# Starting the first attention inside the input projection, with sixteen half-unit fillers

## The chip, the cores and the metric

The kernel runs on one core of one Trainium2 chip. Its engines are TensorE (PE, with its weight loads shown apart as PEld), VectorE (DVE), ScalarE (ACT), GpSimd (POOL) and SyncE (SP), which here issues the loads of weights. Each engine takes its own instructions in the order of the program and waits on semaphores that others raise. The metric is the device time of one execution in microseconds; smaller is better.

## The reference, cut to what matters

The program computes two transformer blocks on 256 tokens of width 1024. The change lies in the first mixer of the first block:

```python
h = rmsnorm(x, g_mix[l])
proj = h @ w_in[l]                      # 1024 x 7936
q_d, k_d, v_d, q_s, k_s, v_s, gate_d, gate_s = split_cols(proj, IN_WIDTHS)
# widths 1536, 1536, 1536, 1024, 128, 128, 1024, 1024
y_dil = dilated_attention(q_d, k_d, v_d)        # 3 groups x 8 heads, merged by one softmax
y_swa = swa_sink_attention(q_s, k_s, v_s, sinks) # 16 query heads, 2 key heads, window 128
mixed = sigmoid(gate_d) * (y_dil @ w_br_dil[l]) + sigmoid(gate_s) * (y_swa @ w_br_swa[l])
x = x + mixed @ w_out[l]
```

A mixture of 32 experts follows, and then the second block (a latent attention, a linear recurrence, two cross attentions, two gated feed-forwards). None of these is edited.

## The kernel before, in words

Weights come in units of 1 MB: 1024 rows by 256 columns. w_in has 31 of them. In the order of the columns, units 0 to 5 give the dilated queries, 6 to 11 the keys, 12 to 17 the values, 18 to 21 the sliding-window queries, 22 its keys and values, and 23 to 30 the gates. Unit 12, 14 and 16 hold the values of heads 0 to 3 of the three groups, 13, 15 and 17 those of heads 4 to 7.

Each unit passes through four engines. SP loads it into one of six raw buffers (`load`, L543 for all of them), and waits for that until the low part of the unit six places before is made. ACT copies it to a high part (`hi`, L1680), DVE subtracts and keeps the low part (`lo`, L2377), each in one of three buffers, so `hi` and `lo` of unit u wait until PE has used unit u - 3. PE multiplies three products (high x high, high x low, low x high), which makes 48 matmuls per unit. DVE or ACT then takes the result out of one of two PSUM banks in turn (`lin_bank`, `lin_evac`). ACT and DVE both have a helper `ahead(u)`: it makes every high (or low) part up to unit u + 2 that is not made yet. Where `ahead` stands in the order of an engine decides when that part is made.

The first attention has 32 steps, 16 of the dilated kind and 16 of the sliding window, taken in 16 pairs (`attend_two` on each engine, `steps_a`). Within pair p, for its steps 2p and 2p + 1, the engines' orders are:

- PE (L953): the scores of pair p + 1 (`score_two`, L924), the transposes of step 2p (`turn`, L874), a filler, the transposes of step 2p + 1, a filler, the products with the values (`mix_two`, L947).
- DVE (L2609): `probs(2p)` and `probs(2p + 1)`, which scale the exponentials (last instruction L2568 or L2576); the copy of a finished output (L2615); `bias_max` of the next two steps (L2542 to L2557); and then `between(2p)` and `between(2p + 1)`.
- ACT (L1813): `copy_turned` of both steps (L1795, L1798), `exps` of the next two steps (L1776, L1780, L1784), then `between(2p)` and `between(2p + 1)`.

So `turn(2p + 2)` on PE waits for `probs(2p + 2)` on DVE, `probs` for `exps` on ACT, `exps` for its place behind `copy_turned(2p + 1)`, and that for `turn(2p + 1)` on PE. In dilated pairs with even p each step reads 128 keys, with odd p 256 keys; in a sliding-window pair the first step reads 128 and the second 256.

Before the change the units 0 to 22 all run ahead of the attention, then two matmuls swap the halves of the window keys (L1275, L1276; kswap), then the attention starts. The eight gate units fill its 32 steps by quarters (`fourth_unit`, L711 to L713). In `between`, ACT calls `ahead` at steps 4k + 1 and DVE at steps 4k + 3, so that in the attention each unit's high part is made in pair 2k and its low part in pair 2k + 1:

```python
            def gates_out(a):           # ACT
                if a % 4 == 1:
                    ahead(u)
...
            def gates_ahead(a):         # DVE
                if a % 4 == 3:
                    ahead(u_in[23 + a // 4])
```

After the attention the branch products follow (`u_br`, L693 and on), whose odd units need the sliding-window output split into high and low parts on ACT and DVE (L1695, L2390).

Of the kernel before, what the change touches and what calls it, by code (L numbers as in the profile page):

```python
# [28 lines left out]
P = 128  # L29
# [88 lines left out]
def build(nc, t, out):  # L118

    with ExitStack() as ctx:  # L120
# [198 lines left out]
        def cut(w, kc, step, n=None):  # L319

            v = kview(w)
            n = n or w.shape[-1]
            first = len(units)
            for a in range(0, n, step):
                b = min(a + step, n)
                units.append((v[:, :, a:b], kc, b - a))
            return range(first, len(units))

        u_in = cut(t["w_in"][0], DC, 256)
        u_br = []  # L330
        wd_, ws_ = kview(t["w_br_dil"][0]), kview(t["w_br_swa"][0])
        for a in range(0, D, 256):
# [65 lines left out]
        def wview(buf, u, kc, n):  # L398
            return buf[u % HL][:, 0:kc * n].rearrange("p (k n) -> p k n", k=kc)
# [272 lines left out]
        def _(pe):  # L672
# [8 lines left out]
            def weights_in(u, i=None, step=6):  # L681
                high_in(u, i, step)
                low_in(u, i, step)
# [33 lines left out]
            def lin_bank():  # L717
                m = st["lin"]
                st["lin"] += 1
                if m >= 2:  # L720
                    pe.wait_ge(lin_evac[m % 2], m // 2)
                return ps[:, 6 + m % 2, :].rearrange("p (c t) -> p c t", c=2)
# [130 lines left out]
            def all_out():  # L853

                for b in range(2):
                    pe.wait_ge(lin_evac[b], (st["lin"] + 1 - b) // 2)
# [53 lines left out]
            def score_two(p):  # L910

                two = steps_a[2 * p:2 * p + 2]
                if p >= 1:
                    pe.wait_ge(att_biased, 2 * p)
                if two[0]["kind"] == "dil":
                    turns = ((0, 2), (1, 0), (0, 0), (1, 1), (0, 1), (1, 2))
                else:
                    turns = ((0, 0), (0, 1), (1, 0), (1, 1))
                shared = two[0]["kind"] == "dil" and two[0]["nk"] > P
                for n, (a, g) in enumerate(turns):  # L920
                    q, k = two[a]["scores"][g][0]
                    if n == 5 and shared:
                        pe.wait_ge(third_scored, st["third"])
                    mm = nc.tensor.matmul(score_bank(two[a], g), q, k, start=True, stop=True)  # L924
                    if n == 0 and shared:
                        st["third"] += 1
                        mm.then_inc(third_scored, 1)
                mm.then_inc(att_scored, 2)
# [21 lines left out]
                if two[1]["last"]:  # L950
                    st["y"] += 1

            def attend_two(PT, between):  # L953
                n = len(steps_a) // 2
                score_two(0)
                for p in range(n):
                    if p + 1 < n:
                        score_two(p + 1)
                    for a in (2 * p, 2 * p + 1):
                        turn(a, steps_a[a])  # L960
                        between(a)
                    mix_two(p, PT)
                st["step"] += len(steps_a)

# [284 lines left out]
            for u in u_in[1:12]:  # L1249
                feature_unit(u)  # L1250
                if u == u_in[2]:
                    pe.wait_ge(consts_landed, 48)
                    rstd_column(1, 5)
            for u in u_in[12:18]:
                token_unit(u)
            for u in u_in[18:22]:
                feature_unit(u)

            u = u_in[22]
            weights_in(u)  # L1260
            o = lin_bank()
            wh, wl = wview(whi, u, DC, 256), wview(wlo, u, DC, 256)
            triple(o[:, 0, :], [(wh[:, k, 0:P], wl[:, k, 0:P], xh[:, k, :], xl[:, k, :]) for k in range(DC)])
            for tt in range(2):
                for k in range(DC):
                    h, l = xh[:, k, tt * P:tt * P + P], xl[:, k, tt * P:tt * P + P]
                    oo = o[:, 1, tt * P:tt * P + P]
                    nc.tensor.matmul(oo, h, wh[:, k, P:256], start=k == 0, stop=False)
                    nc.tensor.matmul(oo, l, wh[:, k, P:256], start=False, stop=False)
                    mm = nc.tensor.matmul(oo, h, wl[:, k, P:256], start=False, stop=k == DC - 1)  # L1270
            mm.then_inc(unit_used, 1)

            all_out()
            pe.wait_ge(consts_landed, 48)
            nc.tensor.matmul(ps[0:HD, 5, 0:T], ident[:, HD:P], ks[:, 0, :], start=True, stop=True)  # L1275
            nc.tensor.matmul(ps[HD:P, 5, 0:T], ident[:, 0:HD], ks[:, 0, :], start=True,  # L1276
                             stop=True).then_inc(kswap_mm, 1)
            pe.wait_ge(kswap_or_early_there, 1)

            def gates_between(a):  # L1280
                fourth_unit(u_in[23 + a // 4], a % 4)

            attend_two(PT_first, gates_between)

            split_in()
            for u in u_br:
# [383 lines left out]
        def _(act):  # L1670
# [141 lines left out]

            def attend_two(PT, between):  # L1813
                n = len(steps_a)
                exps(0, steps_a[0])
                exps(1, steps_a[1])
                for s in range(0, n, 2):
                    copy_turned(s, steps_a[s], PT)
                    copy_turned(s + 1, steps_a[s + 1], PT)
                    if s + 2 < n:  # L1820
                        exps(s + 2, steps_a[s + 2])
                        exps(s + 3, steps_a[s + 3])
                    between(s)
                    between(s + 1)
                st["step"] += n
# [219 lines left out]
            st["hi"] = 2  # L2045
            root()
            stage(u_in[0:12])
            stage(u_in[12:18], lambda a: vd[:, :, a * 256:(a + 1) * 256])
            stage(u_in[18:23])

            def gates_out(a):
                k = a // 4
                if a == 22:
                    split_high(qd[:, 0:4, :], ah[:])
                u = u_in[23 + k]
                if a % 4 == 1:
                    ahead(u)
                if a % 4 == 3:
                    evac(u, st["lin"], sg[:, 2 * k:2 * k + 2, :])
                    st["lin"] += 1  # L2060

            attend_two(PT_first, gates_out)
            split_highs(qs, u_in[-1] + 1)
            for k, u in enumerate(u_br):
                for half in range(2):
# [295 lines left out]
        def _(dve):  # L2361
# [247 lines left out]
            def attend_two(y_of, between):  # L2609
                n = len(steps_a)  # L2610

                def out(s):
                    if steps_a[s]["last"]:
                        dve.wait_ge(att_mixed, s + 1)
                        v.tensor_copy(y_of(st["y"], 1)[:, 0, :], ps[:, 4, 0:T]).then_inc(att_out, 1)  # L2615
                        st["y"] += 1

                bias_max(0, steps_a[0])
                bias_max(1, steps_a[1])
                for s in range(0, n, 2):  # L2620
                    probs(s, steps_a[s])
                    probs(s + 1, steps_a[s + 1])
                    if s:
                        out(s - 1)
                    if s + 2 < n:
                        bias_max(s + 2, steps_a[s + 2])
                        bias_max(s + 3, steps_a[s + 3])
                    between(s)
                    between(s + 1)
                out(n - 1)  # L2630
                dve.wait_ge(att_out, st["y"])
                st["step"] += n
# [265 lines left out]
            column(1, 5)  # L2898
            stage(u_in[4:6], lambda a: qd[:, 8 + 2 * a:10 + 2 * a, :])
            stage(u_in[6:12], lambda a: kd[:, 2 * a:2 * a + 2, :])  # L2900
            stage(u_in[12:18], lambda a: vd[:, :, a * 256:(a + 1) * 256], tokens=True)
            stage(u_in[18:22], lambda a: qs[:, 2 * a:2 * a + 2, :])
            ahead(u_in[22])
            dve.wait_ge(unit_used, u_in[22] + 1)
            v.tensor_tensor(ks[:, 0, :], bank(22)[:, 0, :], rstd[:], ALU.mult)
            for tt in range(2):
                last = v.tensor_scalar(vs[:, tt, :], bank(22)[:, 1, tt * P:tt * P + P], rcol[:, tt:tt + 1], None, ALU.mult)
            last.then_inc(lin_evac[0], 1)
            st["lin"] += 1
            dve.wait_ge(consts_landed, 48)  # L2910
            dve.wait_ge(kswap_mm, 1)
            v.tensor_copy(kswap[:, 0, :], ps[:, 5, 0:T]).then_inc(kswap_or_early_there, 1)

            def gates_ahead(a):
                if a == 21:
                    dve.wait_ge(att_out, 4)
                    dve.sem_inc(h_ready, 1)
                if a == 25:
                    split_low(qd[:, 0:4, :], ah[:], al[:])
                if a % 4 == 3:  # L2920
                    ahead(u_in[23 + a // 4])
                    st["lin"] += 1

            def y_a(k, w):
                return qd[:, k:k + w, :] if k < 4 else qs[:, k - 4:k - 4 + w, :]

            attend_two(y_a, gates_ahead)
            all_out()
            dve.sem_inc(h_ready, 4)
            split_lows(qs, u_in[-1] + 1)  # L2930
# [568 lines left out]
```

## Time and profile before

| what | us |
|---|---|
| median of 3 timed runs | 1700.78 (1700.65 to 1700.83) |
| profiled execution, first to last instruction (its span) | 1698.5 |
| difference of the two | 2.3 |
| PE / PEld / DVE / ACT busy in that span | 1633.7 / 1427.5 / 1331.4 / 1035.4 |

The profile shows one execution. Of this execution it gives the span and no other time, so the 2.3 us stand for what lies ahead of the first and behind the last instruction. Matmuls are pipelined, so a row's duration is longer than the distance to the next start. In rows of the timeline the columns are the start, the duration, engine, source line, operation, output <- inputs, the count, and in brackets how long the engine had been idle and what released it. PEclk is TensorE's granted clock as a share of 2.4 GHz.

### The profile page before, as it was taken

How to read it: one execution, taken by the hardware profiler on the slowest of the kernel's cores; microseconds unless marked ns; L12 is line 12 of the kernel's file. 1: busy time of each engine (PE TensorE's matmuls, PEld its weight loads, DVE VectorE, ACT ScalarE, POOL GpSimd, SP SyncE). 2: the span in 40 equal slices, each digit the busy share in tenths (PEclk: the TensorE clock that was granted, in tenths of full speed). 3: DMA queues.
4: the chain of work that ended last, by engine and by line, in shares of the span. 5: the costliest groups of instructions: out<-in, count | busy, mean ns of one | idle time of the engine just before them, and what ended most of it. 6: DMA issues, size and time to landing. Idle time of an engine off the chain costs nothing.

```text
span 1698.5 us, 27843 instructions
## 1 busy us (share of the span) xinstructions
PE 1633.7 (96%) x10558; PEld 1427.5 (84%) x10558; DVE 1331.4 (78%) x1522; ACT 1035.4 (61%) x1145; POOL 64.0 (4%) x58
## 2 busy tenths in 40 slices
PE   8999989999999999999998998999999999999998
PEld 7998879878877677777776987999999999998887
DVE  6546897874589999999996897778767979777776
ACT  4333676554678999999987554554444484453443
POOL 0000000000000000000003340000000020000000
PEclk9999999999999999999999999999999999999999
DMA  9663126085789999999999443446555455445550
GB/s 327 191 191 103 54 72 202 9 322 184 269 342 422 422 422 423 422 423 423 423 420 338 144 164 105 149 149 202 195 176 171 152 191 185 144 141 194 195 175 25
DMA packets 186669, 393.26 MB, mean 232 GB/s; under 512 B 6992, under 2 KB 151120, under 8 KB 162000
## 3 DMA queue, kind: packets, MB, share of 16 engines
q1 hardware_dynamic: 184496, 383.89, 61.8%
q0 software_dynamic: 2080, 8.10, 1.3%
q8 instruction: 63, 1.03, 0.2%
q14 instruction: 30, 0.25, 0.0%
HBM read 381.34 MB, written 10.62 MB: 231 GB/s over the span
## 4 chain that ended last, share of the span: by engine, by line
PE 58%; DMA 16%; DVE 14%; issue 6%; ACT 5%; SPq 0%; POOL 0%; DVEq 0%; ACTq 0%; POOLq 0%
DMA raw<-w_e_up_dram 13%; PE ps L979 9%; DVE wlo L2377 7%; PE ps L693 5%; PE ps L698 5%; PE ps L985 5%; PE ps L694 5%; PE ps L994 4%; PE ps L1165 3%; PE ps L1120 2%; PE ps L1114 2%; PE ps L1116 2%; ACT whi L1680 2%; PE ps L1036 1%; PE ps L1044 1%
## 5 line engine op out<-in xcount | busy, mean ns | idle before, releaser
L2377 DVE TENSOR_TENSOR wlo<-raw,whi 128x2048 fp32r<-128x2048 f32 (+2 forms) x358 | 811.6, 2279 | 167.4 <-ACT whi L1680 159.6
L1680 ACT ACTIVATE whi<-raw 128x2048 fp32r<-128x2048 f32 (+2 forms) x358 | 675.7, 1891 | 302.0 <-PE ps L985 113.8
L693 PE MATMUL ps<-xh,whi 128*128 128x256 f32 x672 | 166.2, 287 | 3.2 <-DVE xl L2390 2.0
L694 PE MATMUL ps<-xl,whi 128*128 128x256 f32 x672 | 163.9, 284 | 0.0
L1114 PE MATMUL ps<-whi,xh 128*128 128x512 f32 x528 | 160.3, 396 | 0.6 <-ACT whi L1680 0.6
L979 PE MATMUL ps<-xb,whi 128*128 128x512 f32 x672 | 160.2, 390 | 0.0
L1120 PE MATMUL ps<-wlo,xh 128*128 128x512 f32 x528 | 143.7, 396 | 3.2 <-DVE wlo L2377 3.2
L979 PEld LDWEIGHTS ps<-xb,whi 128*128 128x128 f32 x672 | 124.0, 188 | 24.4
L693 PEld LDWEIGHTS ps<-xh,whi 128*128 128x128 f32 x672 | 129.5, 193 | 4.3 <-issue 1.8
L694 PEld LDWEIGHTS ps<-xl,whi 128*128 128x128 f32 x672 | 129.4, 193 | 0.2
L1120 PEld LDWEIGHTS ps<-wlo,xh 128*128 128x128 f32 x528 | 97.0, 188 | 32.8 <-DVE wlo L2377 13.1
L1114 PEld LDWEIGHTS ps<-whi,xh 128*128 128x128 f32 x528 | 97.4, 188 | 21.3 <-ACT whi L1680 1.0
L985 PEld LDWEIGHTS ps<-xb,wlo 128*128 128x128 f32 x672 | 86.2, 191 | 3.3
L698 PE MATMUL ps<-xh,wlo 128*128 128x256 f32 x672 | 88.0, 283 | 0.0
L985 PE MATMUL ps<-xb,wlo 128*128 128x256 f32 x672 | 87.2, 283 | 0.0
L698 PEld LDWEIGHTS ps<-xh,wlo 128*128 128x128 f32 x672 | 83.9, 192 | 0.0
L1165 PE MATMUL ps<-whi,ah 128*64 128x512 f32 (+1 forms) x280 | 75.0, 393 | 5.9 <-issue 2.8
L1165 PE MATMUL ps<-wlo,ah 128*64 128x512 f32 (+1 forms) x280 | 76.0, 397 | 2.0 <-DVE wlo L2377 0.3
L1165 PE MATMUL ps<-whi,al 128*64 128x512 f32 (+1 forms) x280 | 74.6, 392 | 0.0
L1165 PEld LDWEIGHTS ps<-wlo,ah 128*64 128x64 f32 (+1 forms) x280 | 39.9, 150 | 31.5 <-DVE wlo L2377 13.9
L1165 PEld LDWEIGHTS ps<-whi,ah 128*64 128x64 f32 (+1 forms) x280 | 41.3, 149 | 28.7 <-issue 7.4
L1165 PEld LDWEIGHTS ps<-whi,al 128*64 128x64 f32 (+1 forms) x280 | 41.9, 150 | 22.3
(502 smaller groups left out, 3082.2 us busy)
## 6 DMA issues: line engine op xcount, KB each, us to landing
raw<-w_e_gate_dram SPq DMA_DIRECT2D x64, 1024.0 KB, 10.6
raw<-w_e_up_dram SPq DMA_DIRECT2D x64, 1024.0 KB, 10.7
raw<-w_e_down_dram SPq DMA_DIRECT2D x64, 1024.0 KB, 10.5
raw<-ffn_w_gate_up_dram SPq DMA_DIRECT2D x44, 1024.0 KB, 5.1
raw<-w_in_dram SPq DMA_DIRECT2D x30, 1024.0 KB, 5.6
raw<-ffn_w_down_dram SPq DMA_DIRECT2D x22, 1024.0 KB, 4.9
raw<-xa_w_kv_dram SPq DMA_DIRECT2D x16, 1024.0 KB, 5.5
raw<-xa_w_q_dram SPq DMA_DIRECT2D x8, 1024.0 KB, 5.3
```

Of the source, the lines that this page charges most:

```text
L693: nc.tensor.matmul(o[b], wh, h, start=b == 0 and a == 0, stop=False, skip_group_check=True)
L694: nc.tensor.matmul(o[b], wh, l, start=False, stop=False, skip_group_check=True)
L698: mm = nc.tensor.matmul(o[b], wl, h, start=False, stop=b == len(blocks) - 1 and a == len(parts) - 1, skip_group_check=True)
L979: nc.tensor.matmul(ps[:, bank + b, :], wh[:, k, b * P:b * P + P], xb[:, k, :, :].rearrange("p a t -> p (a t)"), start=k == 0, stop=False, ...
L985: mm = nc.tensor.matmul(ps[:, bank + b, 0:T], wl[:, k, b * P:b * P + P], xb_h[:, k, :], start=False, stop=k == DC - 1, skip_group_check=True)
L994: mm = nc.tensor.matmul(o, part[:, 2 * (j % 2) + k, (bank // 2) * P:(bank // 2) * P + P], weights[:, k, cols], start=begin and n == 0, sto ...
L1114: nc.tensor.matmul(o, h[:, k, :], wh[:, k, :], start=part == 0 and k == 0, stop=False)
L1116: nc.tensor.matmul(o, l[:, k, :], wh[:, k, :], start=False, stop=False)
L1120: mm = nc.tensor.matmul(ps[:, s % 2 + 2 * up, :], rows[s][0][:, k, :], wl[:, k, :], start=False, stop=part == 1 and k == 3)
L1165: mm = nc.tensor.matmul(o, src[s % 2][:, 2 * half + k, 0:w], weights[:, k, cols], start=start and k == 0, stop=stop and k == 1)
L1680: nc.scalar.activation(whi[u % HL][:, 0:n], raw[u % RAW][:, 0:n], ACT.Copy).then_inc(hi_ready, 1)
L2377: v.tensor_tensor(wlo[u % HL][:, 0:n], raw[u % RAW][:, 0:n], whi[u % HL][:, 0:n].bitcast(F32), ALU.subtract).then_inc(lo_ready, 1)
```

## The change

The units are stored and loaded in a new order. Places 0 to 12 are unchanged. Places 13 and 14 take units 14 and 16. The last sixteen places, 15 to 30, are the fillers: units 13, 15, 17, 22, 18, 19, 20, 21 and the gates 23 to 30. The first scores stand right behind unit 12; units 14 and 16 run between them and the rest of the attention. Each pair of steps then holds one whole filler unit, a half of it behind each `turn`. Waits are added on PE for the evacuation of values, queries and keys where they are first read (`evacuated`). The key swap moves to pair 5. The evacuation of filler k stands in `between` of pair k + 1. On both ACT and DVE `ahead` now stands in `between(2p + 1)` of every pair.

```diff
-        u_in = cut(t["w_in"][0], DC, 256)
+        fillers = (13, 15, 17, 22, 18, 19, 20, 21, *range(23, 31))
+        in_order = (*range(13), 14, 16, *fillers)
+        in_view = kview(t["w_in"][0])
+        for a in in_order:
+            units.append((in_view[:, :, a * 256:(a + 1) * 256], DC, 256))
+        u_in = [in_order.index(a) for a in range(len(in_order))]
...
-            def attend_two(PT, between):
+            def attend_two(PT, between, before_scores, before_mix):
                 n = len(steps_a) // 2
-                score_two(0)
                 for p in range(n):
                     if p + 1 < n:
+                        before_scores(p + 1)
                         score_two(p + 1)
                     for a in (2 * p, 2 * p + 1):
                         turn(a, steps_a[a])
                         between(a)
+                    before_mix(p)
                     mix_two(p, PT)
...
+            def evacuated(a):
+                m = u_in[a]
+                pe.wait_ge(lin_evac[m % 2], m // 2 + 1)
...
+            def fill(a):
+                n, half = fillers[a // 2], a % 2
+                if a == 10:
+                    evacuated(22)
+                    nc.tensor.matmul(ps[0:HD, 5, 0:T], ident[:, HD:P], ks[:, 0, :], start=True, stop=True)
+                    nc.tensor.matmul(ps[HD:P, 5, 0:T], ident[:, 0:HD], ks[:, 0, :], start=True,
+                                     stop=True).then_inc(kswap_mm, 1)
+                if n < 18:
+                    token_unit(u_in[n], half, 2)
+                elif n == 22:
+                    swa_keys(half)
+                else:
+                    feature_unit(u_in[n], half=half)
+            def before_scores(p):
+                if p == 7:
+                    pe.wait_ge(kswap_or_early_there, 1)
+                if p >= 8:
+                    evacuated(18 + (p - 8) // 2)
+            def before_mix(p):
+                for a in {0: (12, 14, 16), 4: (13, 15, 17), 8: (22,)}.get(p, ()):
+                    evacuated(a)
+            token_unit(u_in[12])
+            evacuated(10)
+            evacuated(11)
+            score_two(0)
+            token_unit(u_in[14])
+            token_unit(u_in[16])
+            attend_two(PT_first, fill, before_scores, before_mix)
...
@@ scalar
+            def fill_out(f):
+                n = fillers[f]
+                if n < 18:
+                    tokens_out(n)
+                elif n < 23:
+                    st["lin"] += 1
+                else:
+                    k = n - 23
+                    evac(u_in[n], st["lin"], sg[:, 2 * k:2 * k + 2, :])
+                    st["lin"] += 1
+            def between(a):
+                if a % 2 == 0 and a >= 2:
+                    fill_out(a // 2 - 1)
                 if a == 22:
                     split_high(qd[:, 0:4, :], ah[:])
-                u = u_in[23 + k]
-                if a % 4 == 1:
-                    ahead(u)
...
+                if a % 2 == 1:
+                    ahead(u_in[fillers[a // 2]])
+            ahead(u_in[12])
+            tokens_out(12)
+            ahead(u_in[14])
+            st["lin"] += 1
+            exps(0, steps_a[0])
+            exps(1, steps_a[1])
+            ahead(u_in[16])
+            tokens_out(16)
+            attend_two(PT_first, between)
+            fill_out(len(fillers) - 1)
...
@@ vector
+            def fill_out(f):
+                n = fillers[f]
+                if n == 22:
+                    swa_keys_out()
+                elif 18 <= n < 22:
+                    scaled_out(u_in[n], qs[:, 2 * (n - 18):2 * (n - 17), :])
+                else:
+                    st["lin"] += 1
+            def between(a):
+                if a % 2 == 0 and a >= 2:
+                    fill_out(a // 2 - 1)
+                if a == 11:
+                    dve.wait_ge(kswap_mm, 1)
+                    v.tensor_copy(kswap[:, 0, :], ps[:, 5, 0:T]).then_inc(kswap_or_early_there, 1)
...
                 if a == 25:
                     split_low(qd[:, 0:4, :], ah[:], al[:])
-                if a % 4 == 3:
-                    ahead(u_in[23 + a // 4])
-                    st["lin"] += 1
+                if a % 2 == 1:
+                    ahead(u_in[fillers[a // 2]])
+            ahead(u_in[12])
+            st["lin"] += 1
+            dve.wait_ge(consts_landed, 48)
+            bias_max(0, steps_a[0])
+            bias_max(1, steps_a[1])
+            ahead(u_in[14])
...
```

## Rows read from the trace of the kernel before

**Rows 1.** The page: the span, and busy time by engine.
```profile
span 1698.5 us, 27843 instructions
PE 1633.7 (96%) x10558; PEld 1427.5 (84%) x10558; DVE 1331.4 (78%) x1522; ACT 1035.4 (61%) x1145; POOL 64.0 (4%) x58
```

**Rows 2.** Busy time by window: the whole attention, and pairs 8 to 15 nearly whole.
```profile
core 0: us, PE busy (x) PEld busy (x) DVE busy (x) ACT busy (x) POOL busy (x), PEclk, DMA share, GB/s
152.12:260.94 108.82, 97.15 (x904) 85.46 (x905) 95.29 (x276) 69.48 (x185) 0.00 (x0) 0.97 0.15 49
217.00:258.14 41.14, 33.64 (x306) 29.29 (x307) 36.84 (x124) 30.22 (x95) 0.00 (x0) 1.00 0.16 53
```

**Rows 3.** Timeline, ACT and DVE: a high part, its low part, the next probs.
```profile
163.74 1.90 ACT L1680 ACTIVATE whi<-raw 128x2048 fp32r<-128x2048 f32 x1
...
167.39 2.29 DVE L2377 TENSOR_TENSOR wlo<-raw,whi 128x2048 fp32r<-128x2048 f32 x1
...
169.60 0.15 DVE L2566 RECIPROCAL sm<-sm 128x1 f32<-128x1 f32 x1
```

**Rows 4.** Timeline of sliding-window pairs, in the order of the chain.
```profile
232.59 0.63 PE L874 MATMUL ps<-c,scr 128*128 128x128 f32 x4 [0.72 <-ACT x L1795]
...
233.25 0.60 ACT L1795 ACTIVATE x<-ps 128x512 f32<-128x512 f32 x1 [0.81 <-PE ps L874]
...
233.74 0.47 ACT L1776 ACTIVATE sm<-rows,sm 128x1 f32<-128x1 f32 x2
...
234.88 0.47 ACT L1776 ACTIVATE sm<-rows,sm 128x1 f32<-128x1 f32 x2
...
236.24 1.04 ACT L1695 ACTIVATE ah<-arena 128x1024 fp32r<-128x1024 f32 x1
...
237.18 0.58 ACT L1753 ACTIVATE arena<-ps 128x512 f32<-128x512 f32 x1
```

**Rows 5.** Timeline: a low part, the probs behind it, the turns they release.
```profile
234.69 2.29 DVE L2377 TENSOR_TENSOR wlo<-raw,whi 128x2048 fp32r<-128x2048 f32 x1
...
236.90 0.15 DVE L2565 TENSOR_TENSOR sm<-sm 128x2 f32<-128x2 f32 x1
...
237.82 0.44 PE L874 MATMUL ps<-c,scr 128*128 128x128 f32 x2 [1.51 <-DVE scr L2576]
...
239.53 0.60 PE L874 MATMUL ps<-c,scr 128*128 128x128 f32 x4
```

**Rows 6.** Timeline in the projection: unit 12 out, a high part, its low part.
```profile
89.91 0.84 ACT L1765 ACTIVATE arena<-ps,sm 128x256 f32<-128x256 f32 x2 [3.84 <-PE ps L787]
90.64 1.91 ACT L1680 ACTIVATE whi<-raw 128x2048 fp32r<-128x2048 f32 x1
...
92.58 2.29 DVE L2377 TENSOR_TENSOR wlo<-raw,whi 128x2048 fp32r<-128x2048 f32 x1 [4.19 <-ACT whi L1680]
```

**Rows 7.** Timeline of dilated pairs: bias_max of 256 keys; turn, copies, exps.
```profile
171.89 1.08 DVE L2542 SCALAR_TENSOR_TENSOR scr<-c,ps 128x256 f32<-128x256 f32 x3 [0.71 <-PE ps L924]
...
174.07 1.08 DVE L2542 SCALAR_TENSOR_TENSOR scr<-c,ps 128x256 f32<-128x256 f32 x3
...
180.09 0.85 PE L874 MATMUL ps<-c,scr 128*128 128x128 f32 x6 [0.67 <-ACT x L1798]
...
180.97 0.60 ACT L1795 ACTIVATE x<-ps 128x512 f32<-128x512 f32 x1 [1.03 <-PE ps L874]
...
181.73 0.62 ACT L1780 ACTIVATE scr<-scr,sm 128x384 f32<-128x384 f32 x1
...
182.33 0.61 ACT L1780 ACTIVATE scr<-scr,sm 128x384 f32<-128x384 f32 x1
```

**Rows 8.** Timeline, PE: first work behind a long gap of another stage.
```profile
1032.73 0.41 PE L1461 MATMUL ps<-c,scr 128*128 128x128 f32 x2 [3.23 <-DVE scr L2576]
```

**Rows 9.** Windows: the start of the attention, and that other stage.
```profile
152.00:162.00 10.00, 7.74 (x48) 6.55 (x49) 7.66 (x24) 2.40 (x7) 0.00 (x0) 0.66 0.00 0
1032.00:1040.00 8.00, 6.71 (x47) 6.37 (x48) 1.75 (x7) 2.04 (x7) 0.00 (x0) 0.79 0.17 58
```

More of the change, by code:

```diff
@@ L1253, in _ @@
                     rstd_column(1, 5)
[L1254 to L1283, printed above, removed]
+            def evacuated(a):
+                m = u_in[a]
+                pe.wait_ge(lin_evac[m % 2], m // 2 + 1)
@@ new lines, in swa_keys @@
+            def swa_keys(half):
+                u = u_in[22]
+                wh, wl = wview(whi, u, DC, 256), wview(wlo, u, DC, 256)
+                if half == 0:
+                    weights_in(u)
+                    st["bank"] = lin_bank()
+                    triple(st["bank"][:, 0, :], [(wh[:, k, 0:P], wl[:, k, 0:P], xh[:, k, :], xl[:, k, :])
+                                                 for k in range(DC)])
+                    return
+                for tt in range(2):
+                    for k in range(DC):
+                        h, l = xh[:, k, tt * P:tt * P + P], xl[:, k, tt * P:tt * P + P]
+                        oo = st["bank"][:, 1, tt * P:tt * P + P]
+                        nc.tensor.matmul(oo, h, wh[:, k, P:256], start=k == 0, stop=False)
+                        nc.tensor.matmul(oo, l, wh[:, k, P:256], start=False, stop=False)
+                        mm = nc.tensor.matmul(oo, h, wl[:, k, P:256], start=False, stop=k == DC - 1)
+                mm.then_inc(unit_used, 1)
@@ L1814, in attend_two @@
                 n = len(steps_a)
-                exps(0, steps_a[0])
-                exps(1, steps_a[1])
                 for s in range(0, n, 2):
@@ L2047, in _, with tokens_out @@
             stage(u_in[0:12])
[L2048 to L2052, printed above, removed]
+            def tokens_out(n):
+                m = st["lin"]
+                if n == 12:
+                    act.wait_ge(col_there, 1)
+                act.wait_ge(unit_used, u_in[n] + 1)
+                for tt in range(2):
+                    last = nc.scalar.activation(vd[:, tt, (n - 12) * 256:(n - 11) * 256],
+                                                ps[:, 6 + m % 2, tt * T:(tt + 1) * T], ACT.Copy, scale=rcol[:, tt:tt + 1])
+                last.then_inc(lin_evac[m % 2], 1)
+                st["lin"] += 1
[12 more added lines that the diff above has]
+                    fill_out(a // 2 - 1)
                 if a == 22:
                     split_high(qd[:, 0:4, :], ah[:])
-                u = u_in[23 + k]
-                if a % 4 == 1:
-                    ahead(u)
-                if a % 4 == 3:
-                    evac(u, st["lin"], sg[:, 2 * k:2 * k + 2, :])
-                    st["lin"] += 1
-            attend_two(PT_first, gates_out)
+                if a % 2 == 1:
[10 more added lines that the diff above has]
+            fill_out(len(fillers) - 1)
             split_highs(qs, u_in[-1] + 1)
@@ L2616, in out @@
                         st["y"] += 1
-                bias_max(0, steps_a[0])
-                bias_max(1, steps_a[1])
                 for s in range(0, n, 2):
@@ L2900, in _, with swa_keys_out @@
             stage(u_in[6:12], lambda a: kd[:, 2 * a:2 * a + 2, :])
[L2901 to L2914, printed above, removed]
+            def swa_keys_out():
+                m = st["lin"]
+                dve.wait_ge(unit_used, u_in[22] + 1)
+                v.tensor_tensor(ks[:, 0, :], bank(m)[:, 0, :], rstd[:], ALU.mult)
+                for tt in range(2):
+                    last = v.tensor_scalar(vs[:, tt, :], bank(m)[:, 1, tt * P:tt * P + P], rcol[:, tt:tt + 1], None,
+                                           ALU.mult)
+                last.then_inc(lin_evac[m % 2], 1)
+                st["lin"] += 1
[6 more added lines that the diff above has]
+                else:
+                    st["lin"] += 1
+            def between(a):
[4 more added lines that the diff above has]
+                    v.tensor_copy(kswap[:, 0, :], ps[:, 5, 0:T]).then_inc(kswap_or_early_there, 1)
                 if a == 21:
@@ L2919, in gates_ahead @@
                     split_low(qd[:, 0:4, :], ah[:], al[:])
-                if a % 4 == 3:
-                    ahead(u_in[23 + a // 4])
-                    st["lin"] += 1
+                if a % 2 == 1:
+                    ahead(u_in[fillers[a // 2]])
+            ahead(u_in[12])
+            st["lin"] += 1
+            dve.wait_ge(consts_landed, 48)
+            bias_max(0, steps_a[0])
+            bias_max(1, steps_a[1])
+            ahead(u_in[14])
+            m = st["lin"]
+            dve.wait_ge(unit_used, u_in[14] + 1)
+            for tt in range(2):
+                last = v.tensor_scalar(vd[:, tt, 512:768], bank(m)[:, tt, :], rcol[:, tt:tt + 1], None, ALU.mult)
+            last.then_inc(lin_evac[m % 2], 1)
+            st["lin"] += 1
+            ahead(u_in[16])
+            st["lin"] += 1
             def y_a(k, w):
                 return qd[:, k:k + w, :] if k < 4 else qs[:, k - 4:k - 4 + w, :]
-            attend_two(y_a, gates_ahead)
+            attend_two(y_a, between)
+            st["lin"] += 1
             all_out()
```

## The prediction

> **What bounds the kernel now.** I read the page first: PE is busy 96% of the span, DVE 78%, ACT 61% [rows 1]. Over the whole run PE is the bound, so time can only come from stretches where it waits. Next I read busy time by window. In the attention, 152.12 to 260.94, PE is busy 97.15 of 108.82 us, so it idles 11.7 us, while DVE is at 95.29 and ACT at 69.48 [rows 2]. This is the place that the change aims at. Last I read the timeline of that stretch, to see what ends PE's waits. The gaps stand in front of `turn` (L874), released by DVE's probs (L2576) or ACT's copies: 0.72 us ahead of one turn, 1.51 ahead of another [rows 4, 5]. So the attention is a loop over four engines, PE turn, ACT copy and exps, DVE probs, PE turn, and PE's own work is only a little shorter than that loop. The weight work of ACT (`hi`) and DVE (`lo`) stands in the same two in-order queues. Today the two never wait for each other: the high part of a unit is made at 163.74 in one pair, and DVE reaches the low part at 167.39 in the next pair, 1.7 us after the high part ended; the probs of the next step start right behind the low part, at 169.60 [rows 3].
>
> **What the change can take out.** The matmuls are the same. What could go is PE's idle time: 11.7 us in the attention [rows 2]; some 2.4 us ahead of it (the last projection unit ends near 149.7, the first scores start at 152.12); and the half-speed stretch at its start. The granted clock averages 0.66 over 152 to 162, which is 6.8 us at 1.2 instead of 2.4 GHz, so about 3.4 us of work lost [rows 9]. Sum: 17.5 us. All of it goes only if PE never waits in the new loop.
>
> **What the change adds: both weight steps in the same pair.** `ahead` now stands in `between(2p + 1)` on both engines. On ACT that place is behind `copy_turned(2p + 1)`, both exps and an evacuation. On DVE it is ahead of `probs(2p + 2)`. Both make the same unit, number 17 + p. So DVE's low part waits for ACT's high part of the same pair, and the next probs are queued behind it. The loop now has the two weight steps in series inside it, once per pair. I add it up from start to start, semaphore latencies included.
>
> A sliding-window pair, from turn(2p + 1) to turn(2p + 3): turn to copy 0.66; copy 0.49; exps of 128 keys 1.14; exps of 256 keys 1.36 (232.59 to 236.24) [rows 4]; gate evacuation 0.53 (0.58 less the overlap of about 0.05 that successive ACT rows show) [rows 4]; start of high to start of low 1.94 [rows 6]; low to probs 2.21; probs to turn 0.92; turn to turn 1.71 with a quarter unit, plus another quarter [rows 5]. A unit is 5.75 us: ACT's 1.91 for the high part plus its idle 3.84 [rows 6]; a quarter is 1.43. Sum: 3.65 + 0.53 + 1.94 + 2.21 + 0.92 + 3.14 = 12.4 us. PE's own work per pair is 33.64 us over 6.4 pairs (41.14 us at 6.45 us a pair) = 5.3 [rows 2], plus the two added quarters, 8.1. So PE idles 4.2 us in each such pair. DVE is not the bound by its sum (36.84 / 6.4 = 5.8, plus half a low part more, 7.0); it idles while it waits for ACT.
>
> A dilated pair. Odd p: turn to copies 0.88; copies 0.76; two exps at 0.60 [rows 7]; high and low 4.15; probs about 0.9; turn with half a unit 3.5. Sum 11.4. Even p: the exps wait for `bias_max` of 256 keys, 2.18 each [rows 7]. Counted from the end of a low part: two probs and an output copy 1.6, two bias_max 4.4, an exps of about 0.9, 4.15, in all 11.2. To these come: the ACT evacuation of a value unit 0.73 in pairs 1 to 3 (89.91 to 90.64) [rows 6]; the first part of a value unit holds 32 of its 48 matmuls, 0.95 more ahead of the second turn, in pairs 0 to 2 (partly under bias_max in even ones); 0.5 in pair 4 because the second half of unit 22 (48 narrow matmuls) keeps PE; 0.5 for the key swap in pair 5; 1.3 in pair 7 because the exps of the sliding window are longer. Pairs 1 to 7: 13.0 + 12.5 + 12.1 + 11.3 + 11.9 + 11.2 + 12.7 = 84.7.
>
> Pairs 8 to 14: 11.9 (unit 21 leaves on DVE) + four at 12.4 + 13.3 (split_high in pair 11, 236.24 to 237.18) [rows 4] + 10.4 (the unit made there is half size) = 85.2.
>
> The start: unit 12 ends at 89.9 [rows 6]; scores 0.9; units 14 and 16 at 5.75 each end at 102.3; scores of pair 1 1.5; turn(0), 32 matmuls 3.8, turn(1) at 107.9. Copies and exps end at about 110.6 (bias_max 2 x 2.18 lies beside the filler), high and low make 114.7. So turn(31) comes at 114.7 + 84.7 + 85.2 + 0.92 + 3.14 = 288.7. In the kernel before it stood at about 258.1, 2.8 ahead of the end of the attention at 260.94 [rows 2]. The last filler is a quarter longer: the end is at 288.7 + 2.8 + 1.4 = 292.9. Difference: 32.0.
>
> Behind the attention DVE has the low part of unit 32 still ahead of the last output copy, since ACT makes its high part only behind copy_turned(31): high from 2.0 us behind turn(31), low until about 6.1, against a mix that is done at 4.3. The output is split 1.8 us later; the first branch unit covers part. Bounds 0 and 2.5; I take 1.1.
>
> Without any change of clock this gives 32.0 + 1.1 = 33 us slower.
>
> **What I cost at nothing.** SP issues the same 31 loads in the new order, and waits for low parts that now come every 11 to 13 us; a load has six buffers' time, so it is not late. POOL's two loads behind the attention move with it. `evacuated` on PE and DVE's wait for the key swap: each waited-for item is finished a pair earlier, or stands on PE ahead of the work that DVE needs it for (queued behind the DVE wait are one low part and probs(12)). If such a wait were late it would cost one evacuation, at most 1 us, and fall into PE's idle time. The added evacuations on DVE (0.7 each) fall into its wait for ACT.
>
> **The clock.** Two stretches show what idle time does: over 1032 to 1040 the granted clock averages 0.79, 3.4 us at 1.2 GHz, and it follows a gap of 3.23 us ahead of 1032.73 [rows 8, 9]; over 152 to 162 the lower level holds 6.8 us [rows 9]. Against that, gaps up to 1.5 us in pairs 9 to 15 leave it at 1.00 [rows 2, 5]. The new loop has gaps of about 4.2 us in the six pairs 8 to 13, and of 2.8 to 4.6 in pairs 0, 1, 2, 4, 6 and 7 by the sums above: 12 gaps. Work behind each is turn, half unit, turn, all of it on the loop. A stretch of 3.4 us costs at most 1.7, nothing if it lies in the gap, 3.4 if it lasts 6.8. I take 1.2 each, near the 1032 case, in which work had resumed: 14 us. Ends: 0 and 41.
>
> The Trainium skill, "TensorE: Matmul & The Clock Gate", section "HAM oscillation — how this bites in real kernels", tells of a loop that waited once per tile and had its clock lowered every single time. By that rule none of the 12 gaps is spared; without it the sum is 1734, with it some 1748. Of a loop the trace of before shows no instance.
>
> Forecast: 1700.8 + 33 + 14 = 1748. The sum is made in the profiled execution (span 1698.5, so 1746 there [rows 1]); the 2.3 us around it I leave as they are.
>
> **Rivals.**
> A, the forecast: series loop, clock lowered at most gaps, 1748. Chance 0.60.
> B, series loop, but clock stays up, as in the windows with small gaps [rows 2]: 1734. The gaps are longer than any of those, so 0.15.
> C, the other side, faster: PE is covered. The place is the wait of `lo` for `hi` in each pair. If ACT reached `hi` before DVE ended bias_max, the probs would come in time and PE's 8.1 us per pair would be the bound. It decides at ACT's queue: copies, exps and evacuation would have to end by about 1.7 us later than DVE's bias_max or sooner, while my sum has them 3 us behind. Gain up to 17.5: 1683. The spare PE time and DVE's 7.0 us per pair speak for it; against it stands the program order. Chance 0.11.
> The Trainium skill, "Perfetto Trace Analysis", "Identifying the Most-Contended Engine", calls matmul busy time a bad measure of headroom and takes the weight loads' instead: with 85.46 of 108.82 [rows 2] the idle time would be 23.4 and rival C end near 1672.
> D, the lower level lasts 6.8 us each time as at 152: 33 + 41, 1775. Chance 0.09.
> E, the waits are hidden about as far as the gain reaches, so the two cancel: 1696 to 1728, 0.05 in all.
>
> **Range and chances.** Each of A's terms can be off by a few us; 1729 to 1770 holds A and B and leaves out C, E and most of D: 0.2 in all. A measurement of this kernel can tell about 0.2% (3.4 us). Faster: C and a little of E, 0.12. Within: 0.02. Slower: 0.86.
>
> **What would show it.** In the profile after: PE idle ahead of L874 released by DVE probs, some 4 us in each sliding-window pair; DVE idle ahead of L2377 (lo) released by ACT's L1680 in every pair, which before was next to nothing; turn(2p + 1) 12 to 14 us apart in pairs 8 to 14; PEclk under 1 between about 110 and 290; the first branch product near 293 to 308 instead of 260.9. Wrong if those waits of DVE are missing, if the lower clock is missing (B), or if the time is found behind the attention.

## The result, and the profile after

The changed kernel takes 1751.67 us (median of 4 runs, 1750.86 to 1752.94) against 1700.72 us before (4 runs, 1699.9 to 1700.83). The ratio is 1.0302, 95% interval 1.0288 to 1.0316: 51 us slower, where 47 were forecast. The profiled execution's span is 1751.1 us against 1698.5.

The page of the kernel after: its span, the busy time of each engine, and PE's granted clock in 40 slices. They answer to [rows 1].

```profile
span 1751.1 us, 27853 instructions
PE 1651.0 (94%) x10558; PEld 1445.3 (83%) x10558; DVE 1328.7 (76%) x1518; ACT 1036.3 (59%) x1149; POOL 64.0 (4%) x58
PEclk9999888999999999999999999999999999999999
```

The same 10558 matmuls, but slices 5 to 7 of the clock line (175 to 306 us) show 8: there the clock was low for a part of the time. The first matmul of the branch products, which ends the attention, stands at 310.90; in the kernel before it stood at 260.94. So 50.0 of the 52.6 us of span lie ahead of it.

Busy time of the kernel after by window (columns as in [rows 2]): pairs 0 to 7, and pairs 8 to 14.

```profile
104.00:202.00 98.00, 80.47 (x680) 75.30 (x677) 56.51 (x125) 37.51 (x70) 0.00 (x0) 0.91 0.26 83
202.00:290.00 88.00, 61.86 (x486) 56.92 (x484) 45.19 (x123) 38.47 (x105) 0.00 (x0) 0.88 0.17 55
```

No engine is full: in the second window PE works 70% of the time, DVE 51%, ACT 44%. In the kernel before DVE was 88% busy in the attention [rows 2]. A loop in which every engine idles is bound by its latency. The waits of 89 to 300 us say which (columns: who waited for whom, us in total, times, longest):

```profile
ACT x L1829 <- PE ps L879: 116.8, 30, 5.1
DVE wlo L2436 <- ACT whi L1714: 81.3, 15, 8.1
PE ps L879 <- DVE scr L2635: 27.9, 7, 5.0
PE ps L879 <- DVE scr L2627: 17.5, 6, 4.4
```

The second line is the new one: the low part waits for the high part 15 times, once (1.1 us) ahead of the loop and then in each of the pairs 0 to 13, 81.3 us in all. In the kernel before, over its attention (152 to 262), the same line read:

```profile
DVE wlo L2377 <- ACT whi L1680: 0.5, 1, 0.5
```

One turn of the loop can be followed in the timeline of the kernel after, in the order of the chain (it answers to [rows 4 to 6]):

```profile
226.61 0.61 PE L879 MATMUL ps<-c,scr 128*128 128x128 f32 x4
227.26 0.60 ACT L1829 ACTIVATE x<-ps 128x512 f32<-128x512 f32 x1 [4.42 <-PE ps L879]
227.75 0.47 ACT L1810 ACTIVATE sm<-rows,sm 128x1 f32<-128x1 f32 x2
...
230.25 0.58 ACT L1787 ACTIVATE arena<-ps 128x512 f32<-128x512 f32 x1
230.72 1.90 ACT L1714 ACTIVATE whi<-raw 128x2048 fp32r<-128x2048 f32 x1
232.66 2.29 DVE L2436 TENSOR_TENSOR wlo<-raw,whi 128x2048 fp32r<-128x2048 f32 x1 [6.45 <-ACT whi L1714]
234.87 0.15 DVE L2624 TENSOR_TENSOR sm<-sm 128x2 f32<-128x2 f32 x1
...
235.80 0.44 PE L879 MATMUL ps<-c,scr 128*128 128x128 f32 x2 [4.04 <-DVE scr L2635]
240.44 0.60 PE L879 MATMUL ps<-c,scr 128*128 128x128 f32 x4
```

The prediction put these links at 0.66, then 0.49 + 1.14 + 1.36, 0.53, 1.94, 2.21, 0.92. Measured: 0.65, 2.99, 0.47, 1.94, 2.21, 0.93. From turn to turn through the half unit (235.80 to 240.44) it took 4.64 where 3.14 were summed. The 1.5 us between are the clock: a stretch at 1.2 GHz lay there, as the windows of this turn and of the 10 us ahead of it show:

```profile
226.60:236.80 10.20, 6.16 (x59) 5.45 (x58) 4.00 (x10) 5.75 (x16) 0.00 (x0) 1.00 0.08 25
236.80:240.20 3.40, 3.40 (x19) 3.40 (x18) 3.02 (x11) 0.00 (x0) 0.00 (x0) 0.50 0.68 238
```

### The profile page after: what moved, and what is told of

It is laid out like the page before. It is cut to its first block, busy times and chain, and to the rows that moved or that the text cites. A ratio compares the mean times of both kernels' runs of the same rounds, so it can differ in the third digit from the quotient of the medians.

```text
span 1751.1 us, 27853 instructions
## 1 busy us (share of the span) xinstructions
PE 1651.0 (94%) x10558; PEld 1445.3 (83%) x10558; DVE 1328.7 (76%) x1518; ACT 1036.3 (59%) x1149; POOL 64.0 (4%) x58
## 4 chain that ended last, share of the span: by engine, by line
PE 57%; DVE 15%; DMA 14%; ACT 8%; issue 5%; SPq 0%; POOL 0%; DVEq 0%; ACTq 0%; POOLq 0%
DMA raw<-w_e_up_dram 11%; PE ps L985 9%; DVE wlo L2436 8%; PE ps L991 5%; PE ps L698 4%; PE ps L703 4%; PE ps L699 4%; PE ps L1171 4%; PE ps L1000 3%; ACT whi L1714 3%; PE ps L1126 2%; PE ps L1120 2%; PE ps L1122 2%; PE ps L1042 1%; PE ps L1050 1%
## 5 line engine op out<-in xcount | busy, mean ns | idle before, releaser
L698 PE MATMUL ps<-xh,whi 128*128 128x256 f32 x608 | 152.4, 290 | 3.6 <-DVE xl L2449 2.5
L699 PE MATMUL ps<-xl,whi 128*128 128x256 f32 x608 | 149.7, 285 | 0.0
L698 PEld LDWEIGHTS ps<-xh,whi 128*128 128x128 f32 x608 | 118.3, 195 | 5.2 <-issue 2.4
L699 PEld LDWEIGHTS ps<-xl,whi 128*128 128x128 f32 x608 | 118.3, 195 | 0.2
L1829 ACT ACTIVATE x<-ps 128x512 f32<-128x512 f32 (+2 forms) x32 | 16.6, 518 | 122.3 <-PE ps L879 122.3
L703 PE MATMUL ps<-xh,wlo 128*128 128x256 f32 x608 | 79.6, 283 | 0.0
L703 PEld LDWEIGHTS ps<-xh,wlo 128*128 128x128 f32 x608 | 75.9, 192 | 0.0
L879 PE MATMUL ps<-c,scr 128*128 128x128 f32 x120 | 21.4, 303 | 48.4 <-DVE scr L2635 30.9
```

The costliest lines, as they stand in the source:

```text
L698: nc.tensor.matmul(o[b], wh, h, start=b == 0 and a == 0, stop=False, skip_group_check=True)
L699: nc.tensor.matmul(o[b], wh, l, start=False, stop=False, skip_group_check=True)
L703: mm = nc.tensor.matmul(o[b], wl, h, start=False, stop=b == len(blocks) - 1 and a == len(parts) - 1, skip_group_check=True)
```

## Experiments

Two theories are told apart first. The series: since ACT makes the high part behind its exps and DVE the low part ahead of the next probs, both of the same unit in the same pair, the two stand inside the loop. The rivals: the loop is long because each gap between two turns now holds twice the filler or because DVE has a low part in every pair; and, for the rest of the loss, the clock.

**The low part one pair later.** On DVE, in the changed kernel:

```diff
                 if a % 2 == 1:
-                    ahead(u_in[fillers[a // 2]])
+                    ahead(u_in[fillers[a // 2]] - 1)
...
-            ahead(u_in[16])
             st["lin"] += 1
```

> The changed kernel with one edit: DVE makes each low part one pair later (low part 16 + p in pair p instead of 17 + p), so that it never needs the high part that ACT makes in the same pair. Theory (the series of high and low part inside the loop of turn, copies, exps, probs is the cause): the loop is open again, PE's own work is the bound. From unit 12's end at 90.3 the PE work is scores 0.9, two units 11.5, the rest of the attention's own work about 43.5, sixteen units 94.5 with the wider unit 22, key swap 0.5: the attention ends near 241 instead of 310.9, DVE's idle time ahead of the low part (81 us from ACT) is gone, the clock stays at 1.00, and the time is 1684 (1680 to 1692). Rival (twice the filler between two turns, or the earlier start, is what stretches the loop, and the weight parts only fill time that is idle anyway): the pairs stay 12 to 14 us apart and the time stays above 1735.

Measured: 1685.27 us (1684.44 to 1686.48), ratio to the kernel before 0.9915 (0.9898 to 0.9931). The attention ends at 244.3. Busy time by window of this kernel:

```profile
104.00:202.00 98.00, 97.89 (x912) 91.22 (x909) 81.05 (x187) 53.53 (x116) 0.00 (x0) 1.00 0.33 103
202.00:240.00 38.00, 38.00 (x346) 35.15 (x345) 33.23 (x92) 26.86 (x76) 0.00 (x0) 1.00 0.34 111
```

PE is full, at full clock, with all fillers and the early start of the change in place. Moving one call by one pair (and, with it, dropping the call ahead of the loop) is worth 66 us. The rival "filler size or early start" is out. DVE's wait for the high part, over 100 to 289 us, falls from 81.3 to 5.0 us, and these 5.0 lie behind the end of the attention at 244.3; inside it no such wait is longer than 0.1 us:

```profile
DVE wlo L2436 <- ACT whi L1714: 5.0, 5, 1.9
```

**The high part early.** The same series broken on the other engine, ACT:

```diff
                 for s in range(0, n, 2):
+                    ahead(u_in[fillers[s // 2]])
                     copy_turned(s, steps_a[s], PT)
...
-                if a % 2 == 1:
-                    ahead(u_in[fillers[a // 2]])
```

> The changed kernel with one edit on the other engine: ACT makes the high part at the head of the pair, ahead of the first copy, where it waits for PE anyway, instead of behind the exps; DVE's order stays. Theory: the series is broken from this side as well, DVE finds the high part ready behind bias_max; DVE's own sum per pair of pairs (about 17 us dilated, 15 sliding) lies just under PE's 18.0 and 16.1, so 1686 (1681 to 1696), perhaps a few us behind the kernel with the low part late, since a low part still stands ahead of the next probs. Rival (it is DVE's queue, the low part ahead of the probs in every pair, whoever it waits for): 1715 or more. Rival (filler size or early start): above 1735.

Measured: 1682.76 us (1681.94 to 1683.95), ratio 0.9896 (0.9880 to 0.9913), attention end at 243.9. DVE still has a low part ahead of the next probs in every pair here, exactly as in the changed kernel; only whom it waits for has changed. So DVE's queue by itself isn't the cause either. I expected it a little behind the kernel above; it is 2.5 us ahead of it by the medians, though the intervals of the two ratios overlap. This is the fastest kernel of the study, 17 us faster than the one before.

**The series alone, in the kernel before.** Old order, old fillers, one edit on ACT:

```diff
-                if a % 4 == 1:
-                    ahead(u)
                 if a % 4 == 3:
+                    ahead(u)
                     evac(u, st["lin"], sg[:, 2 * k:2 * k + 2, :])
```

> The kernel before (old order of units, attention behind the whole projection, quarter fillers) with one edit: ACT calls its ahead at steps 4k + 3 instead of 4k + 1, so that high and low part of a gate unit are made in the same pair, every second pair. Nothing else of the change is in it. Theory (the series alone makes the loop long): from turn(2p + 1) to turn(2p + 3) at odd p the sliding-window loop goes from 6.95 us to 3.65 + 1.94 + 2.21 + 0.92 + 1.71 = 10.4, the dilated one from 7.0 to 9.6; 3 x 2.6 + 4.7 + 3 x 3.5 = 23 us, less some 3 in the even pairs, whose copies no longer stand behind the high part, plus 0 to 8 for the clock: 1724 (1717 to 1732). Rival (the loss of the changed kernel needs its order or its larger fillers): within 3 us of the kernel before.

Measured: 1731.8 us (1730.6 to 1732.27), ratio 1.0181 (1.0166 to 1.0197). Its attention ends at 289.4 instead of 260.9. Turns of this kernel in two sliding-window pairs, and its clock over the attention:

```profile
225.98 0.69 PE L874 MATMUL ps<-c,scr 128*128 128x128 f32 x2 [4.61 <-DVE scr L2575]
229.01 0.60 PE L874 MATMUL ps<-c,scr 128*128 128x128 f32 x4
...
234.33 0.60 PE L874 MATMUL ps<-c,scr 128*128 128x128 f32 x4
243.61 0.69 PE L874 MATMUL ps<-c,scr 128*128 128x128 f32 x2 [5.59 <-DVE scr L2575]
```
```profile
152.00:289.00 137.00, 107.49 (x900) 96.90 (x902) 93.82 (x276) 68.69 (x184) 0.00 (x0) 0.86 0.12 39
```

The even pair passes in 5.3 us (229.01 to 234.33), the odd one, which holds the series, waits 5.59 us ahead of its turn. None of the change's order is in this kernel, and 32 us are lost. The time is at the upper edge of what I expected. The attention takes 28.5 us more, where I had summed 20 and 0 to 8 for the clock: behind the one at its start it holds seven low stretches, two of them of 6.8 us (0.86 over the attention). The other 3.0 us of span lie behind the attention, where I had counted nothing.

**PE kept busy in the gaps.** The changed kernel with the loop left alone; 20 matmuls, whose results the next unit overwrites, are added ahead of the first turn of a pair:

```diff
                         score_two(p + 1)
+                    if p >= 1:
+                        keep_busy(20)
                     for a in (2 * p, 2 * p + 1):
```

> The changed kernel with 20 extra matmuls (128x256, results overwritten) on PE ahead of the first turn of each pair from pair 1 on, 2.4 us of work inside gaps of 2.7 to 5.0 us; the loop itself is not touched. Theory (about 17 of the 51 us come from the half clock behind those gaps): PEclk stays at 1.00 through the attention, sliding-window pairs go from 13.3 to 14.7 us down to 12.4, and the time is 1734 (1730 to 1740). Rival (the lower clock falls mostly into waiting and costs little; the loop is longer than the sum for another reason): 1748 to 1756, as no wait is taken away; where a gap is under 2.4 us it adds up to 1.4.

Measured: 1738.99 us (1736.43 to 1740.54), ratio 1.0227 (1.0210 to 1.0244). Added work made the kernel 12.7 us faster. Two turns of this kernel a pair apart:

```profile
231.97 0.60 PE L879 MATMUL ps<-c,scr 128*128 128x128 f32 x4
241.15 0.44 PE L879 MATMUL ps<-c,scr 128*128 128x128 f32 x2 [1.48 <-DVE scr L2645]
244.29 0.60 PE L879 MATMUL ps<-c,scr 128*128 128x128 f32 x4
```

From 231.97 to 244.29 it is 12.3 us, where the sum without the clock gave 12.4, and turn to turn is back to 3.14. Its windows, for the two of the kernel after:

```profile
104.00:202.00 98.00, 94.58 (x861) 88.42 (x860) 56.97 (x126) 40.87 (x78) 0.00 (x0) 1.00 0.26 82
202.00:290.00 88.00, 78.09 (x665) 72.51 (x664) 51.47 (x143) 39.89 (x112) 0.00 (x0) 0.98 0.21 67
```

The clock is 1.00 and 0.98 instead of 0.91 and 0.88. This kernel is 5 us above my 1734: in the dilated pairs whose gap was small the 2.4 us of added work stand in the way, and one low stretch remained (256 us). From the low part of pair 0 to that of pair 7 it takes 88.8 us at a clock of 1.00, where the sum has 84.7. Pairs 1, 2, 3 and 7 take 13.1, 12.6, 12.1 and 12.7, as summed (13.0, 12.5, 12.1, 12.7); nearly all of the excess stands in pairs 4 and 6 (13.9 and 12.2, for 11.3 and 11.2). Added work can only delay, so 12.7 us is a lower bound for what the clock cost.

**The low part late from pair 8 on only.**

```diff
-                    ahead(u_in[fillers[a // 2]])
+                    ahead(u_in[fillers[a // 2]] - (a >= 16))
```

> As the kernel with the low part one pair later, but only from pair 8 on, the sliding-window half; the eight dilated pairs keep the series. Theory: the loss against a PE-bound loop is 25 us in the dilated half (turn(1) to turn(15) took 91.0 us, PE's work is about 66) and 43 in the sliding half (107.2 against 64.4), so this gives 1708 (1703 to 1714). Rival (one half carries all of it): 1684 or 1752.

Measured: 1716.84 us (1712.56 to 1718.4), ratio 1.0090 (1.0073 to 1.0108): outside my 1703 to 1714. Both halves carry a part, so the rival is out, but my split was off. Read by turn(31) and turn(15): from turn(15) to turn(31) this kernel takes 71.4 us, the fully freed one 65.6, the changed one 107.2. The 35.8 us won are 7 fewer than 43. Pair 7 still makes its low part in series and its loop runs into turn(17); from turn(15) to turn(17) this kernel takes 14.8 us, the freed one 9.1. I had counted that loop to the second half.

**No early start.** In the kernel with the low part late, the first scores go behind units 14 and 16:

```diff
-            score_two(0)
             token_unit(u_in[14])
             token_unit(u_in[16])
+            score_two(0)
```

> The kernel with the low part one pair later (1685.3), but PE makes the first scores only behind units 14 and 16 instead of behind unit 12; the rest of the order stays. It asks what the start ahead of the fillers is worth. In the kernel before, first scores at 152.12 to first turn at 158.06 are 5.9 us with 2.4 us of work in them, and the clock then fell for 6.8 us. Theory (start and covered loop each carry part of the 16 us gained): 3.5 us of waiting come back, and up to 3.4 of clock: 1690 (1688 to 1693). Rival (the gain is all in the loop): 1685.

Measured: 1690.6 us (1688.21 to 1691.28), ratio 0.9937 (0.9922 to 0.9952). The start of its attention:

```profile
101.04 0.94 PE L929 MATMUL ps<-arena 64*128 64x128 f32 x12
104.20 1.66 PE L929 MATMUL ps<-arena 64*128 64x256 f32 x12 [2.23 <-DVE scr L2601]
108.57 0.90 PE L879 MATMUL ps<-c,scr 128*128 128x128 f32 x3 [2.71 <-DVE scr L2627]
```

Two waits of 2.23 and 2.71 us come back, and the clock averages 0.83 over 96 to 116 us. The attention ends at 250.4 instead of 244.3. So of the 15 us that the freed kernel gains, 5 to 6 belong to the early start and some 9 to the covered loop.

**Both apart.** High part at the head of the pair and low part one pair later.

> Both ways at once: high part at the head of the pair on ACT and low part one pair later on DVE. Theory: PE is already the bound with either, so nothing more than 1 to 2 us: 1682 (1680 to 1685). Rival (DVE's or ACT's queue still holds PE back between the turns): 1678 or less.

Measured: 1683.91 us (1682.96 to 1685.24), ratio 0.9901 (0.9886 to 0.9916). Between the two single edits: once PE is full, nothing more is to be had from either queue.

**The tail.** DVE's last `ahead` in the attention is left to the stage behind:

```diff
-                if a % 2 == 1:
+                if a % 2 == 1 and a < 31:
                     ahead(u_in[fillers[a // 2]])
```

> The changed kernel with DVE's last ahead (steps 30 and 31) left out, so that the low part of unit 32 is made by the branch stage, behind the last output copy and its splits. It weighs my term for the stage behind the attention (1.1 us). From the first branch product to the next stage's first matmul the changed kernel takes 82.4 us, the kernel before 80.0, the one with the high part early also 80.0. Theory (low part 32 ahead of the last output copy, and the wait for its high part): 1.1 to 2.4 us faster than the changed kernel, 1749 to 1750.5. Rival (the difference comes from where the clock falls there): no difference, 1751.7.

Measured: 1751.07 us (1748.0 to 1754.74, 5 runs), ratio 1.0300 (1.0286 to 1.0314). By the times this can't be told from the changed kernel. By the profiles the stage from the first branch product to the first matmul behind it takes 81.85 us (310.81 to 392.66), against 82.38 in the changed kernel and 79.95 in the one before. So moving the low part takes off 0.5 us of the 2.4 here. The larger rest agrees in part with the clock: both of these kernels have a low stretch of 3.4 us at 349.5, in the middle of the stage, worth up to 1.7 us. The kernel with PE kept busy (82.60 us) and the one with the low part late from pair 8 on (81.77 us) have one there too; the others have none. The kernel with the low part late from pair 8 on has the same calls from there on as the one with the low part late throughout, whose stage has no such stretch and takes 80.50 us: 1.3 us between them. The stretch is not all, as the series alone in the kernel before makes this stage 82.17 us long without it. The clock in this stage was not tried by itself.

## Why the prediction came out as it did

- The series of high and low part in one pair as the cause: shown. Breaking it on either engine removes the loss, and making it in the kernel before produces one of 32 us.
- The links of the loop: within 0.1 us each in the pair shown above. Where the clock stayed up in the changed kernel (148 to 192 us), the low parts of pairs 4, 5 and 6 follow the one before by 11.5, 12.2 and 11.1 us; the sum had 11.3, 11.9 and 11.2. (Two slips stand in it: the terms of an even dilated pair add up to 11.05 and not 11.2, and those named for pair 4 to more than its 11.3.)
- The start: low part 17 ends at 115.4, predicted 114.7. Unit 12 itself was 0.4 us later than in the kernel before.
- The clock, predicted at 12 gaps by 1.2 us = 14: the term was mis-sized. There were 11 low stretches between 117 and 295 us, ten of 3.4 us and one of 6.8. From the low part of pair 7 to that of pair 14 it took 95.95 us. The sum had 85.2 from end to end, and the shorter last low part ends 1.1 earlier, so 9.7 us went into seven stretches, 1.4 each. Pairs 1 to 7 took 92.4 against 84.7, 7.7 for four stretches. In all 17.4 us. I had taken 1.2 because a stretch may lie in the gap; nearly all of it fell on work.
- Low stretches came with 11 of my 12 gaps. The one that was spared is the gap ahead of pair 5, of 2.73 us at 167.20, while one of 2.74 us at 127.93 was not. A gap of 2.98 us ahead of turn(30), at 300.56, which I had not counted, was spared too. The Trainium skill, "TensorE: Matmul & The Clock Gate", section "HAM oscillation — how this bites in real kernels", tells of a loop whose clock was lowered in every one of its rounds. The trace agrees for these 11 gaps and not for the two that were spared.
- The stage behind the attention, predicted at 1.1: the term was mis-sized, it is 2.4. About half of that stands ahead of the low stretch: the first matmul behind PE's wait of 1.6 us comes 37.66 us into the stage (348.56), against 36.42 (297.36) in the kernel before, 1.2 us later. Moving the low part of unit 32, the mechanism that I had named, takes 0.5 off the stage; what else is in the 1.2 stays open. The other 1.2 us I had left out: they agree with the clock in that stage.
- The sum: 32.0 + 14 + 1.1 = 47 predicted; 32.6 + 17.4 + 2.4 = 52.4 of 52.6 us by the spans (32.6 with the 0.7 us by which the start was late). The profiled execution is the longest of the four; by the medians it is 51.0. Rival B (no clock) would have given 1734, and is what the kernel with PE kept busy comes near to. Rival D (6.8 us at every gap) happened once. Rival C priced the covered loop at 1683; it is not this kernel, but the two in which the named wait is gone take 1682.8 and 1685.3.

## What to carry to other kernels

When a call that feeds one in-order queue is moved, look at what the other queues have in the same round: a producer behind the chain on one engine and its consumer ahead of the chain on the next put both into the loop, although no engine is full. Keep a round between them; the buffers for it were there all along. Before pricing a loop by the busiest engine, sum its links once around from start to start, and where the sum leaves TensorE idle in each round for as long as here (2.7 to 5.0 us, with a low stretch at 11 of 13 such gaps), add the work that then runs at half the clock.

## What the runs showed of the hardware

In the changed kernel the sliding-window pairs came to one length: turn(2p + 1) of pairs 8, 9, 10, 11, 12, 13 and 14 stand at 213.29, 226.61, 240.44, 254.26, 268.93, 282.61 and 296.29, and the low stretches between them begin 13.65 us apart. A loop of 12.4 us was drawn out to 13.7 (14.7 in pair 11, with its extra split). The 12.4 us and the 1.3 to 1.4 that a stretch cost make up the 13.7. In pair 11 the stretches kept their distance of 13.65. Whether the loop and the stretches hold each other at this length was not tried.

The stretch at 349.5 us began 0.9 us behind a gap of only 1.6 us (346.96 to 348.56). In the kernel before the same gap (295.76 to 297.36) was followed by none; of the ten kernels here, all with this gap, four have a stretch behind it. Windows of the kernel after, and of the one before:

```profile
346.00:356.00 10.00, 8.00 (x54) 7.62 (x53) 8.89 (x10) 4.23 (x6) 0.00 (x0) 0.83 0.01 2
```
```profile
294.00:304.00 10.00, 8.00 (x63) 7.49 (x62) 9.46 (x10) 4.84 (x6) 0.00 (x0) 1.00 0.01 2
```

Both are busy for 8.00 of 10 us with the same stage, at 0.83 and at 1.00 of the clock. What made the one fall and not the other is left open.

The Trainium skill, "Perfetto Trace Analysis", section "Identifying the Most-Contended Engine", calls matmul busy time a poor measure of how near TensorE is to its limit, and takes the weight loads' busy share (beside the share of peak arithmetic) for its headroom. The trace agrees on the first: in the attention of the kernel before, matmul busy time left 11.7 us to gain, and 17.0 were gained by its end (260.94 to 243.9). The bare share of the weight loads left 23.4, too much. The freed kernel shows what that share is when PE never waits: 35.15 of 38.00 us, 92.5%. Held against this, the kernel before had 85.46 / 0.925 = 92.4 us of work in 108.8, an estimate of 16.4 us to gain. That it comes so near to 17.0 is partly chance, since some 2.4 of the 17.0 lie ahead of this window; the 11.7 us of idle time and the 3.4 of half clock [rows 9] make 15.1 in it.
